# Fetching the next stage's first inputs inside the stage before it, in an 8-core attention and FFN layer

**Profiler page.** One profiled execution on the slowest core, in us unless ns is written; L12 is line 12 of the kernel. 1 busy time (PEld: TensorE's weight loads), 2 busy tenths in 40 slices (PEclk: granted clock), 3 DMA queues, 4 the chain that ended last, 5 costly groups with the idle time before them and its releaser, 6 DMA issues. The chain is left out here.

```text
span 1162.0 us, 18937 instructions; the slowest of 8 cores (1145.0 to 1162.0 us)
## 1 busy us (share of the span) xinstructions
PE 1012.6 (87%) x7186; PEld 886.0 (76%) x7186; DVE 647.0 (56%) x1401; ACT 529.0 (46%) x1111; POOL 221.3 (19%) x344
## 2 busy tenths in 40 slices
PE   2869999999999999979587598878898788999996
PEld 0168889899898988969476487776677548999995
DVE  0059565565555656336078867675558345555544
ACT  1074343443434434154143488877761334434343
POOL 0002202022020220202232183478442000000000
PEclk9889999999999999999798599998899798999998
DMA  8851524515245252443564344311134822544530
GB/s 238 235 171 38 182 67 161 195 56 178 73 164 179 64 177 69 178 152 138 179 222 135 116 146 130 93 55 56 56 109 150 257 105 92 198 182 176 205 127 37
DMA packets 68396, 160.95 MB, mean 139 GB/s; under 512 B 6833, under 2 KB 35409, under 8 KB 63186
## 3 DMA queue, kind: packets, MB, share of 16 engines
q1 hardware_dynamic: 68306, 159.74, 42.6%
HBM read 127.32 MB, written 32.39 MB: 137 GB/s over the span
## 5 line engine op out<-in xcount | busy, mean ns | idle before, releaser
L426 PE MATMUL acc<-h_hi,w_hi_r 128*128 128x256 f32 x640 | 185.2, 289 | 5.6 <-DVE h_lo_r L700 3.6
L426 PE MATMUL acc<-h_hi,w_lo_r 128*128 128x256 f32 x640 | 182.9, 286 | 0.0
L426 PE MATMUL acc<-h_lo_r,w_hi_r 128*128 128x256 f32 x640 | 182.9, 286 | 0.0
L426 PEld LDWEIGHTS acc<-h_hi,w_hi_r 128*128 128x128 f32 x640 | 124.8, 195 | 6.3 <-DVE h_lo_r L700 4.0
L426 PEld LDWEIGHTS acc<-h_lo_r,w_hi_r 128*128 128x128 f32 x640 | 124.7, 195 | 0.0
L426 PEld LDWEIGHTS acc<-h_hi,w_lo_r 128*128 128x128 f32 x640 | 124.6, 195 | 0.0
L433 PE MATMUL acc<-w_hi_r,h_hi 128*128 128x512 f32 (+1 forms) x320 | 114.5, 358 | 0.0
L433 PE MATMUL acc<-w_hi_r,h_lo_r 128*128 128x512 f32 (+1 forms) x320 | 112.9, 353 | 0.0
L433 PE MATMUL acc<-w_lo_r,h_hi 128*128 128x512 f32 (+1 forms) x320 | 112.6, 352 | 0.0
L909 POOL TENSOR_TENSOR sq<-ytmp 128x512 f32<-128x512 f32 x20 | 23.3, 1163 | 454.0 <-ACT ytmp L579 454.0
L2573 PE MATMUL ga<-h_hi,gu_hi 128*128 128x256 f32 x352 | 100.3, 285 | 4.0 <-DVE h_lo_r L2719 4.0
(11 more groups left out here) (310 smaller groups left out, 2259.4 us busy)
## 6 DMA issues: line engine op xcount, KB each, us to landing
records<-recb SPq DMA_DIRECT2D x9, 2832.0 KB, 11.1
gu<-w_gate_up SPq DMA_DIRECT2D x22, 1024.0 KB, 6.3
mod_w<-w_mod_rest SPq DMA_DIRECT2D x128, 128.0 KB, 2.2
rin<-records SPq DMA_DIRECT2D x22, 512.0 KB, 3.7
wd<-w_down SPq DMA_DIRECT2D x22, 512.0 KB, 4.1
xt<-x_chain SPq DMA_DIRECT2D x7, 1024.0 KB, 6.4
w_hi<-w_mod SPq DMA_DIRECT2D x3, 2048.0 KB, 19.7
w_lo<-w_state SPq DMA_DIRECT2D x3, 2048.0 KB, 17.9
```

The costliest lines, as they stand in the source:

```text
L426: mm = pe.matmul(a[:, c * BT:(c + 1) * BT], w[:, k, at], h[:, k, :], start=k == 0 and n == 0, stop=k == KD - 1 and n == 2)
```

**Starting point.**

| | before |
|---|---|
| time, median of 3 runs | 1164.91 us (1164.5 to 1168.96) |
| profiled execution | 1164.13 us, span 1162.0 us on its slowest core (5) |
| TensorE busy, of the span | 1012.6 us (87%) |
| VectorE busy, of the span | 647.0 us (56%) |
| ScalarE busy, of the span | 529.0 us (46%) |
| DMA, mean over the span | 160.95 MB, 139 GB/s |

**Computes.**

```python
h_x = modulate(rmsnorm(x, attn_norm), sh1, sc1)          # and h_c from the context
p = h @ w_in                                             # q, k, v, gates of both head groups
qkv = silu(conv3(p_q, p_k, p_v)); k = l2norm(k); q = l2norm(q) * DK**-0.5
# per direction, scanned over [context, then tokens], S is 128 x 128 per head:
#   gated delta rule:  S = exp(g) (I - beta k k^T) S + beta k v^T ;  o = S^T q
#   gated linear attn: S = diag(exp(gk)) S + k v^T              ;  o = S^T q
mix = concat(head_norm(o_a) * silu(z), head_norm(o_b) * silu(bg))
x = x + g1 * (mix @ w_out)
x = x + g2 * ((silu(h2 @ w_gate) * (h2 @ w_up)) @ w_down)   # h2 = modulate(rmsnorm(x))
return rmsnorm(x, final_norm)
```

**Change tried.** Four things are different. The constants `ident` and `ones` lie in a tile `unit` that is loaded once, in the projections, and kept for all three stages; the FFN's load of them is gone, and the mixers' table has only the constants behind them. The space of the first weight group, low and high parts, is allocated outside the stages as `first` (the FFN later keeps its gate and up weights there). After the Q1 job, the last that reads this group, the projections' queue issues the mixers' table and the three `prep` pieces of steps 0 and 1 for both directions into that space, 13 transfers, ahead of the stores of the own records. In the mixers, the keys `kring` have semaphores of their own: the gate sums wait for the three `prep` pieces alone and the key products for the keys alone. The keys of steps 0 and 1 are still issued after the barrier, now first in the queue; from step 2 on the order of the queue is as before. The tiles `exb`, `k_dec`, `product`, `esm`, `nbd` and two of `state_b` move to the same space.

```diff
+class Early:
+    def __init__(self, a, b, tab_in, prep_in):
...
+        self.tab = in_b((NTAB - C_TRI) * P).rearrange("p (c n) -> p c n", n=P)
+        self.prep = [[in_a(PREP), in_b(PREP)], [in_a(PREP), in_a(PREP)]]
...
+    def load_tab(self, sp, t, a, b, sem):
+        sp.dma_start(self.table(a, b), t["table"].rearrange("p (a b) -> p a b", b=P)[:, a:b, :]).then_inc(sem, 16)
+
+    def load_prep(self, sp, rec, d, q):
+        c, s, x = chunk_at(q, d), self.prep_in[d][q % 2], self.prep[d][q % 2]
+        gk = R_GK + 256 * direction(q, d)
+        sp.dma_start(x[:, PK:PGK], rec[c, :, R_BKTOK:R_GK]).then_inc(s, 16)
+        sp.dma_start(x[:, PGK:PBV], rec[c, :, gk:gk + 256]).then_inc(s, 16)
+        sp.dma_start(x[:, PBV:PREP], rec[c, :, R_BV:R_BV + 512]).then_inc(s, 16)
...
@@ stage_project
             store(OWN)
+            sp.wait_ge(rec_out, 16)
+            sp.wait_ge(job_full, full(OWN, "Q1"))
+            early.load_tab(sp, t, C_TRI, C_W, early.tab_in)
+            for q in range(2):
+                for d in range(2):
+                    early.load_prep(sp, rec, d, q)
             sp.wait_ge(qk_done, norm_no(OWN, "Q1"))
...
@@ stage_mixers
-                sp.dma_start(kring[d][:, ring(q), :], rec[c, :, R_KT:R_KT + 512]).then_inc(s, 16)
-                sp.dma_start(part(d, q, PK, PGK), rec[c, :, R_BKTOK:R_GK]).then_inc(s, 16)
-                sp.dma_start(part(d, q, PGK, PBV), rec[c, :, gk:gk + 256]).then_inc(s, 16)
-                sp.dma_start(part(d, q, PBV, PREP), rec[c, :, R_BV:R_BV + 512]).then_inc(s, 16)
+                sp.dma_start(kring[d][:, ring(q), :], rec[chunk_at(q, d), :, R_KT:R_KT + 512]).then_inc(keys_in[d][q % 2], 16)
+                if q >= 2:
+                    early.load_prep(sp, rec, d, q)
...
-            sp.dma_start(tab[:, 0:C_W, :], table[:, 0:C_W, :]).then_inc(tab_in, 16)
             both(load_prep, 0)
             both(load_prep, 1)
...
             def gates(d, q):
-                pe.wait_ge(prep_in[d][q % 2], 64 * (q // 2 + 1))
+                pe.wait_ge(prep_in[d][q % 2], 48 * (q // 2 + 1))
...
             def key_products(d, q):
-                pe.wait_ge(prep_in[d][q % 2], 64 * (q // 2 + 1))
+                pe.wait_ge(keys_in[d][q % 2], 16 * (q // 2 + 1))
...
@@ stage_ffn
-            sp.dma_start(tab[:, :, :], t["table"][:, 0:2 * P].rearrange("p (a b) -> p a b", a=2)).then_inc(tab_in, 16)
...
-            pe.wait_ge(tab_in, 16)
             pe.wait_ge(sums_in, 32)
```

More of the change, by code:

```diff
@@ L195, in mod_parts, with cutter, cut, table @@
     return range(MOD_PARTS * b // OWN, MOD_PARTS * (b + 1) // OWN)
-def stage_project(nc, t, rec, ext, col, silu_c, sel, mod_sums):
+class Early:
+    def __init__(self, a, b, tab_in, prep_in):
+        def cutter(x, at=0):
+            def cut(n):
+                nonlocal at
+                at += n
+                return x[:, at - n:at]
+            return cut
+        in_a, in_b = cutter(a), cutter(b)
+        self.tab = in_b((NTAB - C_TRI) * P).rearrange("p (c n) -> p c n", n=P)
+        self.prep = [[in_a(PREP), in_b(PREP)], [in_a(PREP), in_a(PREP)]]
+        self.exb, self.k_dec = [in_a(256), in_a(256)], [in_b(256), in_b(256)]
+        self.product = in_b((SUB // 2) ** 2)
+        self.state_b = [x.rearrange("p (a n) -> p a n", a=2) for x in (in_a(256), in_b(256))]
+        self.esm = [in_a(RING * 12).rearrange("p (q n) -> p q n", q=RING) for d in range(2)]
+        self.nbd = [in_b(RING * HA).rearrange("p (q n) -> p q n", q=RING) for d in range(2)]
+        self.tab_in, self.prep_in = tab_in, prep_in
+    def table(self, a, b):
+        return self.tab[:, a - C_TRI:b - C_TRI, :]
+    def load_tab(self, sp, t, a, b, sem):
[6 more added lines that the diff above has]
+        sp.dma_start(x[:, PBV:PREP], rec[c, :, R_BV:R_BV + 512]).then_inc(s, 16)
+def stage_project(nc, t, rec, ext, col, silu_c, sel, mod_sums, unit, first, early):
     with ExitStack() as ctx:
@@ L203, in stage_project @@
         ctx.callback(clear)
-        tab = sb("tab", [P, 2, P])
+        tab = unit
         ident, ones = tab[:, 0, :], tab[:, 1, :]
-        w_raw, w_lo = zip(*[overlay(nc, sb, f"w_lo{g}", [P, KD, n]) for g, n in enumerate(GROUP_COLS)])
-        hi_space, w_hi = zip(*[overlay(nc, sb, f"w_hi{g}", [P, KD, n]) for g, n in enumerate(GROUP_COLS)])
+        w_raw, w_lo = zip(first[0], *[overlay(nc, sb, f"w_lo{g}", [P, KD, n]) for g, n in enumerate(GROUP_COLS) if g])
+        hi_space, w_hi = zip(first[1], *[overlay(nc, sb, f"w_hi{g}", [P, KD, n]) for g, n in enumerate(GROUP_COLS) if g])
         h_raw, h_lo = overlay(nc, sb, "h_lo", [P, 2, KD, BT])
@@ L976, in group_of, with stage_mixers @@
     return next(g for g, steps in enumerate(GROUPS) if n in steps)
-def stage_mixers(nc, t, rec, ext, mixed, mod_sums, sel, keep, wout_in, sums_halves, sums_in, outb, z, z_in):
+def stage_mixers(nc, t, rec, ext, mixed, mod_sums, sel, unit, early, keep, wout_in, sums_halves, sums_in, outb, z, z_in):
     dirs = (0, 1)
@@ L986, in stage_mixers @@
         pair = lambda name: [sem(f"{name}_{s}") for s in ("lane0", "lane1")]
-        tab = sb("tab3", [P, NTAB, P])
         masks = sb("masks3", [P, 2, NMASK, P], I8)
-        ident, ones = tab[:, C_ID, :], tab[:, C_ONE, :]
+        ident, ones = unit[:, 0, :], unit[:, 1, :]
         blocks_in, blocks, solved, turned_rows, turned_cols = keep["blocks_in"], keep["blocks"], keep["solved"], keep["turned_rows"], keep["turned_cols"]
         decay, rin_odd, invT_odd = keep["decay"], keep["rin_odd"], keep["invT_odd"]
-        product = sb("product", [P, (SUB // 2) ** 2])
+        product = early.product
         kring, sring = two("kring", [P, RING, 512]), two("sring", [P, RING, HA, P])
-        prep = [[sb(f"prep{d}{u}", [P, PREP]) for u in range(2)] for d in dirs]
+        prep = early.prep
         rin = [[sb(f"rin{d}0", [P, TAIL]), rin_odd[d]] for d in dirs]
@@ L1001, in stage_mixers @@
         exq = [x[1][:, :, :].rearrange("p h n -> p (h n)") for x in (low32, low64)]
-        esm, nbd, gb = two("esm", [P, RING, 12]), two("nbd", [P, RING, HA]), two("gb", [P, 2, 2])
-        gsm, exb, k_dec = two("gsm", [P, 12]), two("exb", [P, 256]), two("k_dec", [P, 256])
+        esm, nbd, gb = early.esm, early.nbd, two("gb", [P, 2, 2])
+        gsm, exb, k_dec = two("gsm", [P, 12]), early.exb, early.k_dec
         qkd = [[sb(f"qkd{d}{u}", [P, HA, P]) for u in range(2)] for d in dirs]
@@ L1012, in stage_mixers @@
         back_a, saved_fwd = sb("back_a", [P, HA, P]), sb("saved_fwd", [P, HA, P])
-        state_b = [sb(f"state_b{m}", [P, 2, P]) for m in range(3)]
+        state_b = [sb("state_b0", [P, 2, P]), *early.state_b]
         ext_in = [sb(f"ext_in{i}", [P, D]) for i in range(TB)]
@@ L1031, in stage_mixers @@
         tab_in, tab_w_in, masks_in, masks_done, picks_in, ext_in_done = (
-            sem("tab_in3"), sem("tab_w_in"), sem("masks_in3"), sem("masks_done"), sem("picks_in"), sem("ext_in_done"))
+            early.tab_in, sem("tab_w_in"), sem("masks_in3"), sem("masks_done"), sem("picks_in"), sem("ext_in_done"))
         zero_v, zero_p, stays_done = sem("zero_v"), sem("zero_p"), sem("stays_done")
         rec_in = [[sem(f"rec_in{d}{u}") for u in range(2)] for d in dirs]
-        prep_in = [[sem(f"prep_in{d}{u}") for u in range(2)] for d in dirs]
+        prep_in, keys_in = early.prep_in, [[sem(f"keys_in{d}{u}") for u in range(2)] for d in dirs]
         gc_full, gr_full, gl_done, esm_done, relu_done, decay_done, ex_done, kd_done, nbd_done = map(
@@ L1052, in stage_mixers @@
         last = (P - 1, 0)
-        const = lambda c, e: tab[:, c + e, :]
-        w_cols = lambda e, a, b: tab[:, C_W + 5 * e + a:C_W + 5 * e + b, :].rearrange("p a b -> p (a b)")
+        const = lambda c, e: early.table(c + e, c + e + 1)[:, 0, :]
+        w_cols = lambda e, a, b: early.table(C_W + 5 * e + a, C_W + 5 * e + b).rearrange("p a b -> p (a b)")
         mask4 = lambda e, m: rows(masks[:, e, m, :], HA)
@@ L1139, in load_prep @@
             def load_prep(d, q):
-                gk = R_GK + 256 * direction(q, d)
-                c, s = chunk_at(q, d), prep_in[d][q % 2]
                 if q >= 2:
@@ L1147, in load_prep @@
                 wait(sp, ks_full[d], q - RING + 1)
-                sp.dma_start(kring[d][:, ring(q), :], rec[c, :, R_KT:R_KT + 512]).then_inc(s, 16)
-                sp.dma_start(part(d, q, PK, PGK), rec[c, :, R_BKTOK:R_GK]).then_inc(s, 16)
-                sp.dma_start(part(d, q, PGK, PBV), rec[c, :, gk:gk + 256]).then_inc(s, 16)
-                sp.dma_start(part(d, q, PBV, PREP), rec[c, :, R_BV:R_BV + 512]).then_inc(s, 16)
+                sp.dma_start(kring[d][:, ring(q), :], rec[chunk_at(q, d), :, R_KT:R_KT + 512]).then_inc(keys_in[d][q % 2], 16)
+                if q >= 2:
+                    early.load_prep(sp, rec, d, q)
             def load_wout(k):
                 sp.dma_start(keep["wout"][k], t["w_out"][0, k * P:(k + 1) * P, :]).then_inc(wout_in, 16)
-            table = t["table"].rearrange("p (a b) -> p a b", b=P)
```

(24 more changed lines are left out.)

**After the run.** Change in run time: -0.62%.

The changed kernel takes 0.9938 of the time of the kernel before (95% interval 0.9916 to 0.9960): medians 1167.14 and 1160.38 us of 24 runs each, measured together. By the ratio, which leaves out the runs in which some cores were held at a lower clock and took longer, as happens with either kernel, that is 7.2 us off 1167.14 us (4.7 to 9.8).

The account below looks back on a forecast made before the run. The prediction took the kernel, where two stages meet, to be bound by the latency of a chain beginning at the barrier, not TensorE or DMA bandwidth. 5.8 + 0.5 = 6.3 us turned 1164.9 into 1158.6 us, range 1155.0 to 1162.3.

Parts of the forecast that it names:

- the start of the mixers: Mixers after the barrier: key products start 5.0 to 6.4 us earlier than at 578.17; 5.8 us taken as gain.
- the start of the FFN: FFN's start: TensorE's 6.09 us table wait goes, VectorE's wait for `mixed` sets the pace; 0.5 us gain with the bytes.
- the gate sums, freed by 7.1 us, would not set the gain: Mixers' start on TensorE: gate sums can run at the barrier, some 7.6 us earlier, but the key products stand next.
- The landing of the keys: Mixers' start: keys issued at about 568.73, 256 KB landing in 3.0 us alone or 4.5 us in the crowd.
- the rest of the stage would move as much as VectorE's first row: Mixers: VectorE's work hangs on its first gate sums, so the rest of the stage should move by as much.
- the early transfers cost nothing where they are issued: Last projection jobs: TensorE computes on and the queue waits anyway, so nothing was charged for the moved loads.
- the rival that they hold up the stores of the own records: End of projections: 13 early transfers delay the stores the barrier waits for, making the time about 1167 us.

**Why the prediction was right, and what it mis-sized.**

The forecast was 6.3 us off, most of it (5.8) at the start of the mixers and 0.5 at the start of the FFN; measured were 7.2 us (4.7 to 9.8). The parts that were forecast came out near their size: 5.55 us at VectorE's first sums and 0.5 us at the FFN's first gate/up product. Two parts that the sum did not have, 1.1 us further on in the mixers and 0.8 us in the FFN, are told below; the profiled stages together gained 8.0 us, and the measured interval can't tell 6.3 from 8.0.

**The main cause** is the latency of the first chain behind the barrier. In the kernel before, TensorE's first mixer instruction waited for a table and a record that were issued only when the barrier had opened, so VectorE got its first gate sums 12.20 us after it; with table and record fetched under the last projection jobs it gets them after 6.65 us, and the mixers take 329.4 instead of 336.1 us (means of 8 cores). With the same tiles at the same new place, the same semaphores, and only these transfers issued after the barrier again, the sums came at 12.00 us, the mixers took 335.8 us and the whole kernel 0.9985 of the time before (0.9955 to 1.0014). So the other parts of the change do not make the mixers shorter by themselves.

**That the gate sums, freed by 7.1 us, would not set the gain** was right. The next instruction on TensorE, the key products, waits for keys that are still fetched after the barrier, and moved by 6.0 us only. The run with 512 KB of masks put ahead of the keys shows it: gate sums at the barrier still, key products 2.2 us later, VectorE's first sums 2.3 us later, mixers 1.9 us longer.

**The landing of the keys** was taken from transfers of the same size, 3.0 us alone (this one a store to DRAM, not a load) and 4.5 us in a crowd; the key products in fact began 2.96 us after the barrier, 3.13 us after the issue of their keys (means of 8 cores, 2.74 to 4.06), at the short end. The Trainium skill, DMA: Bandwidth & Descriptors, section "Anatomy of one DMA", gives a fixed part of about 2.0 us and the bytes over 436 GB/s for transfers issued by GpSimd; for 262,144 bytes that makes an estimate of 2.6 us. The keys here go through SyncE's queue, which that section does not speak of; the earliest of the 8 cores began its key products 2.74 us after the issue, so the trace comes near the estimate at that end.

**What the key products won was not all passed on.** They are 6.0 us earlier, VectorE's sums 5.55 us. The difference is TensorE's clock, which the sum had left out. The stretches of core 5 at the mixers' start: from:to, its length, then for PE, PEld, DVE, ACT and POOL the busy time and instructions, then the granted clock as a share of full speed, the DMA share and GB/s. First before the change:

```profile
576.00:578.00 2.00, 1.61 (x6) 1.41 (x6) 0.00 (x0) 0.00 (x0) 0.00 (x0) 0.50 0.82 248
578.00:580.00 2.00, 2.00 (x11) 2.00 (x11) 0.00 (x0) 0.52 (x3) 0.00 (x0) 0.50 1.07 396
580.00:582.00 2.00, 2.00 (x16) 1.92 (x16) 0.56 (x3) 0.61 (x3) 0.00 (x0) 0.98 1.08 377
```

and after it:

```profile
568.00:570.00 2.00, 1.94 (x6) 1.60 (x6) 1.78 (x4) 1.16 (x1) 2.00 (x6) 0.50 0.50 130
570.00:572.00 2.00, 1.27 (x6) 1.21 (x6) 0.97 (x4) 0.52 (x3) 2.00 (x9) 0.50 1.12 327
572.00:574.00 2.00, 2.00 (x12) 2.00 (x11) 0.00 (x0) 0.00 (x0) 1.94 (x6) 0.53 0.85 311
574.00:576.00 2.00, 2.00 (x14) 1.82 (x13) 0.68 (x4) 1.41 (x6) 0.89 (x2) 1.00 0.08 26
```

In both, TensorE comes to the mixers after an idle stretch and begins at half clock (0.50, 1.2 GHz). Before, it worked without a break from 576.39 and had the full clock (2.4 GHz) from about 580, in time for the group of eight matmuls that feeds VectorE's first sums; that group took 1.11 us, in the timeline before:

```profile
579.98 1.11 PE L1210 MATMUL bank_g<-tab,prep 128*128 128x128 f32 x8
```

After, it waits 0.73 us for the keys, has the full clock only at about 574, and the same group took 1.64 us, 0.5 us more. Over the 8 cores the group took 1.43 us before and 1.79 after, and the key products ahead of it 2.00 and 2.08: together the 0.4 us that were lost. The Trainium skill, TensorE: Matmul & The Clock Gate, Part 1, says that "the default state is throttled, and activity releases the throttle"; these rows agree.

**That the rest of the stage would move as much as VectorE's first row** held: 5.55 us at that row, 6.4 us where the first group's blocks are turned, 6.7 us over the mixers. The extra 1.1 us was not forecast. The cores of one execution differ by 2 to 6 us in the length of their mixers, so two means of eight can't tell whether it is real, but all five kernels together can: from VectorE's first sums to the stage's end it is 323.9 us before and 323.8 with the early transfers put back behind the barrier, and 322.7, 322.4 and 322.5 in the change, with the masks ahead of the keys and with step 0 alone fetched early. That is 1.3 us between the means of 16 and of 24 cores, with a standard error of 0.4 if each core counts as a measurement of its own. So it seems to come with the early fetch and not with the new places; which later wait became shorter is open.

**That the early transfers cost nothing where they are issued** was right, and the rival that they hold up the stores of the own records fell by the trace: the last of the 13 was issued at 541.6, the first store at 550.13. From TensorE's last projection matmul to the mixers' first instruction it is 5.06 us before and 4.94 us after, and from the last store of `recb`, ahead of the early transfers, to the barrier 43.5 and 43.9 us (means of 8 cores, single ones 41.9 to 45.5).

**At the FFN's start** 0.5 us were forecast, because only VectorE's wait for `mixed` counts there and one issue leaves the queue ahead of it. The wait that went, TensorE's 6.09 us for the table, was twelve times as long, but does not stand in the chain of work that ended last (followed back from the last instruction), which in both kernels goes back to the transfer of `mixed` and not to the table. VectorE's first sum came 0.75 us earlier and the first gate/up product 0.5 us; with the early transfers of the mixers put back behind the barrier the two still came 0.6 and 0.4 us earlier than before, so the FFN's part is apart from the mixers'. The FFN as a whole gained 1.3 us; the other 0.8 us are below.

**What to carry to other kernels.**

Behind a barrier, count the latency of the first chain, not the bytes: fetch under the stage before what the first instructions need, into space whose last reader is done. Separate semaphores let each instruction wait for its own transfers alone; what they are worth beside the early fetch was not tried. Fetching step 0 alone was worth as much as steps 0 and 1, so half of the records' space is enough. Then look for the next transfer in the same chain (here the keys), since it, not the wait that was removed, decides how much is gained: with 512 KB put ahead of the keys VectorE's start came 2.3 us later and the stage ended 1.9 us later. Fetching the keys early too was not tried.

**What was not expected of the hardware.**

The FFN's gate/up products became faster by themselves. The chain of work that ended last, core 5, start, length, engine and line of one piece of 48 matmuls, first before and then after:

```profile
987.07 5.75 PE ga L2573 x48
```

```profile
970.88 5.71 PE ga L2607 x48
```

All 20 such pieces in the chain take 5.75 us before and 5.71 us after, on each of the 8 cores (one piece of the 160 after took 5.72); 20 times 0.04 us is 0.8 us, the rest of the FFN's 1.3 us. All 8 cores have 5.71 us too in each of the three other kernels with the new arrangement (transfers put back behind the barrier, masks ahead of the keys, step 0 alone early), also where the mixers are as slow as before. The code of these products is the same and TensorE waits for nothing there; what differs is the SBUF space from which they read the gate and up weights, with all that moved along with it. Whether the place is the cause was not tried.
